# Where a tensor engine's queue takes up its streamed products: 27 moved into mLSTM's rows and scores, 31 taken from the RG-LRU scan, and smaller moves elsewhere

## The chip, the cores and the metric

The kernel runs on one core of a Trainium2 chip. The metric is the device time of one execution in microseconds, the median of several runs. The core's engines run side by side, each in the order of its own instruction queue: TensorE (PE in the rows) for matrix products, VectorE (DVE), ScalarE (ACT), GpSimd (POOL) and SyncE (SP), which here issues most of the DMAs. They wait for one another on semaphores.

## The reference

One inference step of two layers over 256 prompt tokens and 8 decoded ones (264 columns), width 1024, in float32. Each layer is a mixer and a feed-forward part (dense SwiGLU in layer 0, the top 2 of 8 experts in layer 1), each with a residual and a layer norm. The mixer:

```
def _mixer(x, st, p, l):
    u = x @ p['w_in'][l] + p['b_in'][l]
    (rw, mqk, mv, mo, mi, mf, gq, gk, gv, gg, ga, rx, ry, gates) = _split(u, IN_SIZES)
    ...
    o_a = _rwkv7(rw, ...)      # per-token delta rule, 4 heads of 64
    o_b = _mlstm(mqk, mv, mo, mi, mf, ...)   # chunkwise matrix memory, running-max stabiliser
    o_c = _gla(gq, gk, gv, gg, ga, ...)      # gated linear attention
    o_d = _rglru(rx, ry, ...)                # conv, gates, associative scan
    up = jnp.einsum('blgc,gcd->blgd', branches, p['w_branch'][l])
    gate = jax.nn.sigmoid(gates.reshape(B, L, N_BRANCH, D))
    merged = jnp.einsum('blgd,blgd->bld', gate, up)
    out = merged @ p['w_out'][l]
```

`w_in` has 26 tiles of 128 columns for the branches' inputs (u tiles) and 32 for the merge gates; the up projections (`w_branch`) are 32 output tiles of two products each.

## The kernel before, in words

In a mixer each of the three working engines has two kinds of work. The *head* is the chain of the four branches, written out in the order RG-LRU (rg), mLSTM (ml), GLA (gl), RWKV-7 (rw); its products write the PSUM tensor mW. The *stream* is a Python generator (`streamed`, one for each engine) that gives out, one piece at a time, the work that all branches share. Its products write the four banks of the PSUM tensor mA in turn.

The stream's order is the list STREAM: 13 pairs of u tiles, then for each branch four pairs of gate tiles, with the up projections of a finished branch and the products of the decoded tokens' states ("tails", such as `ml.dvb`) between them. On PE a piece is one product, 1414 in a layer: the first two pairs of u tiles are plain float32 products (8 for a tile), the later tiles are 24 products in fp32r, from a rounded weight (hi) and the remainder (lo); up projections and tails are plain. On ACT a piece is half of a weight's rounding (L969), the copy of a tile with its bias or tanh (L975, L982), or a step of a tail such as `n1root` (the Ln and Exp of mLSTM's head norm, L931 and L933): 121 in a layer. On DVE it is half of a weight's remainder (L1565), the product of a gate and an up tile (L1578), the sum of two branches (L1584), or a step of a tail: 140 in a layer.

`fill(point)` gives out as many pieces as the engine's table (PE_FILL, ACT_FILL, DVE_FILL) has for that point:

```
def fill(point):
    for _ in range(table.get(point, 0)):
        next(work)
```

On PE and ACT a point stands ahead of the wait of the same name, as in

```
fill("rw.ops")
pe.wait_ge(*dve_of.at("rw.ops", l))
```

so its pieces cover that wait; on DVE the points named link1, link2, ... lie between an instruction and the wait for its own result. What the points don't give out comes at the end ("rest"). The order of the stream is the same on all engines and in both layers; only how far it has come at each point of the head is set by the tables. A piece carries its own waits: a product waits for the remainders of its weight (`w.lo`) and for its bank to be emptied by the piece four tiles back, a remainder for the rounding, a rounding for the weight's DMA and its place. Both layers run the same tables.

Points in the order of PE's head: loads9, (alpha), rg.conv, (gates), rg1, rg2, ml.qk, (transposes), ml.rows, ml.dec_rows, (spread), ml.gcol, then the scores: logd0, logd1, qk0, logd2, logd3 (each head's logd is four products, two of them of 4 rows; the scores' products have 64 rows), kw3, ml.abs, ml.h, ml.cout, gl.ops, gl.turned, gl.attn, gl.state, gl.y, rw.wa, rw.g, rw.ops, rw.turned, and for each half g of the RWKV chain again, bk, l, p2, p4, p8, q2, et, e (three), wt, z, s, z, s; then rw.y1, n0.sq, rest.

Of the kernel before, what the change touches and what calls it, by code (L numbers as in the profile page):

```python
# [72 lines left out]
def gate_behind(tail):  # L73
# [18 lines left out]

PE_FILL = {"loads9": 24, "rg.conv": 114, "rg1": 450, "ml.gcol": 14, "ml.kw3": 7, "ml.abs": 1, "ml.h": 52,
    "ml.cout": 54, "gl.turned": 4, "gl.attn": 17, "gl.state": 32, "gl.y": 44, "rw.wa": 13, "rw.ops": 91,
# [4 lines left out]
ACT_FILL = {"u.tile5": 13, "rg.gates": 5, "rg.loga": 16, "rg.gelu_in": 1, "rg.var": 1, "ml.conv": 14, "ml.rows": 3,  # L101
    "ml.logd0": 2, "ml.num": 1, "gl.cum": 4, "gl.state": 10, "rw.mixed": 3, "rw.wa": 1, "rw.g": 3, "rw.cum": 4,
    "rw.p20": 16, "rw.p80": 3, "rw.wt0": 3, "rw.p21": 5, "rw.et1": 2, "rw.wt1": 3, "rw.state3": 1, "n0.centred": 3,
    "n0.var": 1}
DVE_FILL = {"u.tile1": 2, "u.tile5": 4, "link2": 1, "link3": 1, "lg.exp": 2, "link6": 1, "link7": 1, "link9": 1,
    "link10": 1, "link14": 1, "link15": 1, "link19": 1, "rg.exp": 1, "link21": 1, "link22": 1, "link23": 1, "rg1": 1,
    "link25": 1, "link26": 1, "link27": 1, "link28": 1, "ml.qk0": 5, "ml.qk1": 1, "ml.emb": 2, "link30": 1,
    "link31": 1, "ml.c": 3, "link34": 1, "gl.og": 1, "link35": 2, "gl.exp": 1, "gl.turn": 5, "gl.attn": 2,
# [5 lines left out]


PAIR = 6 * FC
# [212 lines left out]
def program(nc, A, O):  # L329
    with ExitStack() as ctx:  # L330
# [448 lines left out]
        def filler(work, table):  # L779
# [4 lines that stand above are left out]
                if point == "rest":  # L784
                    for _ in work:
                        pass
            return fill
# [103 lines left out]
        def _(act):  # L891
# [23 lines left out]
            for l in range(DEPTH):  # L915
# [73 lines left out]

                fill = filler(streamed(), ACT_FILL)  # L990

# [386 lines left out]
        def _(dve):  # L1378
# [229 lines left out]
            for l in range(DEPTH):  # L1608
                layer[0] = l
                fill = filler(streamed(), DVE_FILL)  # L1610
                links[0], between[0] = 0, fill
# [614 lines left out]
        def _(pe):  # L2226
# [52 lines left out]
            for l in range(DEPTH):  # L2279
# [73 lines left out]
                def streamed():  # L2353

                    n = up = 0
                    for item in STREAM:
                        if item[0] in ("u", "gate"):
                            w = of_pair[l, n]
                            kind, i0 = ("u", 2 * n) if item[0] == "u" else ("gate", 2 * n - NU)
                            if n < PLAIN:  # L2360
                                yield from plain_pair(kind, f"{kind}.tile", l, i0, w, xs)
                            else:
                                if n == PLAIN:
                                    pe.wait_ge(x_lo, 6 * l + 2)
                                for q in range(2):
                                    yield from split_tile(kind, l, i0 + q, w, q, f"{kind}.tile")
                            n += 1
                            continue
                        if item[0] == "tail":
                            yield from tail_of(item[1])  # L2370
                            continue
                        _, g, q2 = item
                        w = of_up[l, g]
                        if q2 == 0:
                            pe.wait_ge(*w.landed)
                            pe.wait_ge(*dve_of.at({RG: "rg.out", ML: "mt.branch", GL: "gt.branch", RW: "rw.branch"}[g], l))
                        wb = w.raw.rearrange("p (k n) -> p k n", k=2)
                        for q in range(2):
                            f = P * (2 * q2 + q)
                            yield from tile("up", l, up, [wb[:, k, f:f + P] for k in range(2)],  # L2380
                                            [BRANCH[g][:, k, :] for k in range(2)], "mg.up")
                            up += 1

                fill = filler(streamed(), PE_FILL)

# [518 lines left out]
```

## Time and profile before

| | us |
|---|---|
| median of 3 runs (lowest, highest) | 1759.38 (1758.04, 1766.01) |
| the profiled execution, its own time | 1759.09 |
| its span, first to last instruction | 1757.3 |
| PE busy | 1695.5 |
| DVE busy | 1367.3 |
| ACT busy | 938.8 |

The span is the time between the first and the last instruction of the profiled execution; 1.8 us of its time lie outside. Busy time of PE is modelled, because products are pipelined. In the span, the mixer of layer 0 takes the time from 9 us (first product) to 316 us (last up projection), the mixer of layer 1 that from 557 us to 866 us; feed-forward parts and experts fill the rest.

### The profile page before, as it was taken

The page shows a single profiled execution, that of the slowest core. Times are in us where ns is not written, and L with a number is a line of the kernel's source. Part 1 is how long each engine was busy: PE and PEld are TensorE (multiplying, and loading weights), DVE is VectorE, ACT ScalarE, POOL GpSimd, SP SyncE. Part 2 cuts the span into 40 slices and gives each one's busy share as a digit, 9 for nine tenths or more (in the row PEclk, how much of TensorE's full clock was granted, in tenths as well). Part 3 has the DMA queues.
Part 4 walks back from the last instruction along what each step waited for, and adds up shares of the span by engine and source line. Part 5 has one row for each costly group of instructions (what it writes and reads, how often), then busy time and mean ns, then how long its engine had stood idle before and what let it go on. Part 6 is the DMA issues. An engine that isn't in the chain of part 4 may idle for free.

```text
span 1757.3 us, 27695 instructions
## 1 busy us (share of the span) xinstructions
PE 1695.5 (96%) x10755; PEld 1435.7 (82%) x10755; DVE 1367.3 (78%) x1696; ACT 938.8 (53%) x984; POOL 15.2 (1%) x32
## 2 busy tenths in 40 slices
PE   7998999999999999899999999999999999999996
PEld 6977888899998987697867778787877878787885
DVE  4867775575564877776578989898998989898995
ACT  4534423244333552442426677766777777776773
POOL 1000000000001000000000000000000000000000
PEclk9989999999999999999999999999999999999998
DMA  7523223355552543231727899898998989898970
GB/s 274 193 99 119 92 97 135 135 201 175 186 192 87 172 154 95 104 133 62 285 100 290 343 342 354 326 346 324 358 340 336 355 327 350 328 359 332 355 291 25
DMA packets 59602, 402.80 MB, mean 229 GB/s; under 512 B 8704, under 2 KB 9376, under 8 KB 11600
## 3 DMA queue, kind: packets, MB, share of 16 engines
q1 hardware_dynamic: 54432, 393.60, 60.5%
q0 software_dynamic: 1600, 3.97, 0.7%
q10 hardware_dynamic: 3440, 3.41, 0.6%
q8 instruction: 91, 1.49, 0.3%
q14 instruction: 39, 0.32, 0.0%
HBM read 396.47 MB, written 4.49 MB: 228 GB/s over the span
## 4 chain that ended last, share of the span: by engine, by line
PE 85%; DVE 10%; ACT 2%; issue 1%; DMA 1%; POOL 0%; DVEq 0%; ACTq 0%; SPq 0%; POOLq 0%
PE mA L2228 56%; PE mW L2228 27%; DVE slots_rounded L1565 1%; PE mA L2136 1%; DVE SCR L1406 1%; PE mW L2231 1%; DMA slots<-in_w_in_dram 0%; DVE V L1992 0%; PE mW L2113 0%; DVE SCR L1720 0%; DVE SQ L1968 0%; DVE BIG L1789 0%; DVE SQ L1971 0%; DVE SCR L1408 0%; DMA small<-in_m_dram 0%
## 5 line engine op out<-in xcount | busy, mean ns | idle before, releaser
L1191 DVE TENSOR_TENSOR ring_low<-ring,WH 128x2048 fp32r<-128x2048 f32 x216 | 490.6, 2288 | 39.8 <-ACT WH L798 39.2
L798 ACT ACTIVATE WH<-ring 128x2048 fp32r<-128x2048 f32 x212 | 405.9, 1920 | 123.4 <-PE mA L2228 76.9
L2228 PE MATMUL mA<-XH,slots_rounded 128*128 128x264 f32 x1696 | 362.4, 290 | 3.4 <-DVE SCR L1481 2.8
L2228 PEld LDWEIGHTS mA<-XH,slots_rounded 128*128 128x128 f32 x1696 | 277.8, 189 | 11.6 <-issue 5.7
L2228 PE MATMUL mA<-WH,XEH 128*128 128x512 f32 x704 | 281.4, 400 | 2.2 <-issue 2.2
L2228 PE MATMUL mA<-WH,XEL 128*128 128x512 f32 x704 | 275.7, 392 | 0.0
L2228 PE MATMUL mA<-ring_low,XEH 128*128 128x512 f32 x584 | 230.0, 394 | 0.0
L2228 PE MATMUL mA<-XL,slots_rounded 128*128 128x264 f32 x672 | 192.6, 287 | 0.0
L2228 PEld LDWEIGHTS mA<-WH,XEH 128*128 128x128 f32 x704 | 132.5, 188 | 35.0 <-issue 4.6
L2228 PEld LDWEIGHTS mA<-WH,XEL 128*128 128x128 f32 x704 | 132.7, 188 | 32.4
L1191 DVE TENSOR_TENSOR more_low<-more_ring,WH 128x2048 fp32r<-128x2048 f32 x48 | 109.9, 2289 | 30.4 <-ACT WH L798 30.4
L2228 PEld LDWEIGHTS mA<-XL,slots_rounded 128*128 128x128 f32 x672 | 126.7, 189 | 3.3 <-issue 2.2
L2228 PEld LDWEIGHTS mA<-ring_low,XEH 128*128 128x128 f32 x584 | 109.8, 188 | 22.7
L982 ACT ACTIVATE BIG<-mA,half 128x264 f32<-128x264 f32 x64 | 30.8, 481 | 179.1 <-PE mA L2228 179.1
L2228 PE MATMUL mA<-BIG,slots 128*128 128x264 f32 x512 | 121.9, 388 | 3.4 <-DVE BIG L1584 2.5
L2228 PE MATMUL mW<-WH,HEH 128*128 128x512 f32 x352 | 117.5, 415 | 0.0
L798 ACT ACTIVATE WH<-more_ring 128x2048 fp32r<-128x2048 f32 x48 | 92.0, 1920 | 47.3 <-PE mA L2228 45.2
L2228 PEld LDWEIGHTS mA<-BIG,slots 128*128 128x128 f32 x512 | 94.2, 190 | 19.3 <-DVE BIG L1584 3.4
L2228 PE MATMUL mW<-WH,HEL 128*128 128x512 f32 x352 | 110.0, 393 | 0.0
L1565 DVE TENSOR_TENSOR slots_rounded<-slots,slots_rounded 128x1024 fp32r<-128x1024 f32 x84 | 100.3, 1220 | 6.7 <-ACT slots_rounded L969 5.6
L1157 ACT ACTIVATE FWH<-slots 128x2048 fp32r<-128x2048 f32 x34 | 65.2, 1922 | 73.5 <-PE mA L2228 46.3
L969 ACT ACTIVATE slots_rounded<-slots 128x1024 fp32r<-128x1024 f32 x84 | 84.5, 1052 | 14.6 <-DMA slots<-in_w_in_dram 11.0
(453 smaller groups left out, 2946.5 us busy)
## 6 DMA issues: line engine op xcount, KB each, us to landing
ring<-in_moe_dram SPq DMA_DIRECT2D x216, 1024.0 KB, 4.9
slots<-in_w_in_dram SPq DMA_DIRECT2D x58, 1024.0 KB, 4.9
more_ring<-in_moe_dram SPq DMA_DIRECT2D x48, 1024.0 KB, 4.9
slots<-in_ffn_up_dram SPq DMA_DIRECT2D x22, 1024.0 KB, 5.0
slots<-in_ffn_down_dram SPq DMA_DIRECT2D x12, 1024.0 KB, 4.8
slots<-in_w_branch_dram SPq DMA_DIRECT2D x8, 1024.0 KB, 5.0
slots<-in_w_out_dram SPq DMA_DIRECT2D x8, 1024.0 KB, 4.9
con<-in_const_dram SPq DMA_DIRECT2D x1, 1314.5 KB, 14.1
```

The costliest lines, as they stand in the source:

```text
L798: nact.activation(WH[:, HI_SLOT[j % PAIR], :], expert_slot(j), ACT.Copy).then_inc(weights_hi, 1)
L969: nact.activation(halves_of(w.rounded, half), halves_of(w.raw, half), ACT.Copy).then_inc(hi_done, 1)
L982: nact.activation(GT[:, gate % GR, :], acc("gate", l, gate), ACT.Tanh, scale=0.5, bias=hc("bgate", KT * item[1] + 2 * item[2] + q))\
L1157: nact.activation(w.rounded, w.raw, ACT.Copy).then_inc(hi_done, 2)
L1191: v.tensor_tensor(expert_low(j), expert_slot(j), WH[:, HI_SLOT[j % PAIR], :].bitcast(F32), ALU.subtract)\
L1406: v.scalar_tensor_tensor(dst[:, i, back:TP], src[:, i, 0:TP - back], pc(w, 4 * i + 3 - back), dst[:, i, back:TP], MUL, ADD)
L1565: v.tensor_tensor(halves_of(w.low, half), halves_of(w.raw, half), halves_of(w.rounded, half).bitcast(F32), SUB).then_inc(lo_done, 1)
L2136: ins = nc.tensor.transpose(mA[:, 2 + b, P * q:P * q + P], HT[:, b, P * q:P * q + P], C("ident"))
L2228: return nc.tensor.matmul(out, w, x, start=start, stop=stop, skip_group_check=True)
L2231: return nc.tensor.transpose(out, x, C("ident", n, n))
```

## The change

Only the three tables change. In PE's table the sums of the points rise from 1328 to 1356 of the 1414 pieces (rest falls from 86 to 58); ACT's stays 118 and DVE's 128.

```diff
-PE_FILL = {"loads9": 24, "rg.conv": 114, "rg1": 450, "ml.gcol": 14, "ml.kw3": 7, "ml.abs": 1, "ml.h": 52,
-    "ml.cout": 54, "gl.turned": 4, "gl.attn": 17, "gl.state": 32, "gl.y": 44, "rw.wa": 13, "rw.ops": 91,
-    "rw.turned": 118, "rw.bk0": 11, "rw.l0": 29, "rw.p20": 11, "rw.p40": 5, "rw.p80": 5, "rw.q20": 17, "rw.et0": 8,
-    "rw.e0": 8, "rw.e1": 8, "rw.e2": 5, "rw.wt0": 2, "rw.s0": 1, "rw.z1": 1, "rw.s1": 1, "rw.again1": 1,
-    "rw.bk1": 24, "rw.l1": 25, "rw.p21": 3, "rw.p41": 2, "rw.p81": 14, "rw.q21": 16, "rw.et1": 8, "rw.e3": 8,
-    "rw.e4": 4, "rw.e5": 3, "rw.wt1": 5, "rw.s2": 22, "rw.z3": 6, "rw.s3": 6, "rw.y1": 6, "n0.sq": 28}
-ACT_FILL = {"u.tile5": 13, "rg.gates": 5, "rg.loga": 16, "rg.gelu_in": 1, "rg.var": 1, "ml.conv": 14, "ml.rows": 3,
-    "ml.logd0": 2, "ml.num": 1, "gl.cum": 4, "gl.state": 10, "rw.mixed": 3, "rw.wa": 1, "rw.g": 3, "rw.cum": 4,
-    "rw.p20": 16, "rw.p80": 3, "rw.wt0": 3, "rw.p21": 5, "rw.et1": 2, "rw.wt1": 3, "rw.state3": 1, "n0.centred": 3,
-    "n0.var": 1}
-DVE_FILL = {"u.tile1": 2, "u.tile5": 4, "link2": 1, "link3": 1, "lg.exp": 2, "link6": 1, "link7": 1, "link9": 1,
-    "link10": 1, "link14": 1, "link15": 1, "link19": 1, "rg.exp": 1, "link21": 1, "link22": 1, "link23": 1, "rg1": 1,
-    "link25": 1, "link26": 1, "link27": 1, "link28": 1, "ml.qk0": 5, "ml.qk1": 1, "ml.emb": 2, "link30": 1,
-    "link31": 1, "ml.c": 3, "link34": 1, "gl.og": 1, "link35": 2, "gl.exp": 1, "gl.turn": 5, "gl.attn": 2,
-    "gl.kv": 2, "u.tile25": 1, "link40": 1, "state_out": 2, "link41": 1, "link42": 1, "link43": 1,
-    "rw.ksum": 1, "rw.ksqrt": 3, "link44": 4, "link45": 1, "rw.exp": 3, "link46": 1, "link47": 1,
-    "rw.turn": 12, "rw.bk0": 5, "rw.l0": 4, "rw.p40": 1, "rw.p80": 1, "rw.q0": 3, "rw.et0": 2, "rw.e0": 1,
-    "rw.e1": 1, "rw.z0": 2, "rw.s0": 1, "rw.bk1": 3, "rw.l1": 2, "rw.p41": 5, "rw.p81": 2, "rw.q1": 2, "rw.e5": 1,
-    "rw.z2": 4, "n0.var": 2}
+PE_FILL = {"loads9": 34, "rg.conv": 108, "rg1": 419, "ml.gcol": 11, "ml.kw3": 1, "ml.abs": 1, "ml.h": 52,
+    "ml.cout": 16, "gl.turned": 4, "gl.attn": 12, "gl.state": 31, "gl.y": 46, "rw.wa": 14, "rw.ops": 98,
+    "rw.turned": 103, "rw.bk0": 15, "rw.l0": 16, "rw.p20": 15, "rw.p40": 18, "rw.p80": 7, "rw.et0": 16, "rw.e0": 8,
+    "rw.e1": 15, "rw.e2": 2, "rw.s0": 1, "rw.z1": 1, "rw.s1": 1, "rw.again1": 1, "rw.bk1": 17, "rw.l1": 31,
+    "rw.p21": 4, "rw.p41": 5, "rw.p81": 13, "rw.q21": 9, "rw.et1": 9, "rw.e3": 12, "rw.e4": 4, "rw.e5": 3,
+    "rw.wt1": 17, "rw.s2": 19, "rw.z3": 6, "rw.s3": 8, "rw.y1": 6, "n0.sq": 45, "gl.ops": 39, "ml.qk": 14,
+    "ml.dec_rows": 8, "ml.qk0": 4, "rw.z0": 2, "rw.again0": 5, "rg2": 8, "ml.rows": 1, "ml.logd2": 1}
+ACT_FILL = {"u.tile5": 13, "rg.gates": 5, "rg.loga": 15, "rg.gelu_in": 1, "rg.var": 2, "ml.conv": 14, "gl.cum": 1,
+    "gl.state": 8, "rw.mixed": 4, "rw.wa": 1, "rw.g": 2, "rw.cum": 3, "rw.p20": 18, "rw.p80": 4, "rw.wt0": 1,
+    "rw.p21": 6, "rw.et1": 2, "rw.wt1": 4, "n0.centred": 3, "n0.var": 2, "ml.logd2": 1, "u.tile19": 6, "ml.logd1": 2}
+DVE_FILL = {"u.tile5": 4, "link2": 1, "lg.exp": 2, "link6": 1, "link7": 1, "link15": 1, "rg.exp": 2, "link21": 1,
+    "link25": 3, "link27": 1, "link28": 1, "ml.qk0": 5, "ml.qk1": 1, "ml.emb": 2, "link30": 1, "link31": 1,
+    "ml.c": 3, "link34": 1, "link35": 3, "gl.exp": 1, "gl.turn": 5, "gl.attn": 2, "gl.kv": 2, "u.tile25": 1,
+    "link40": 1, "link41": 1, "link42": 1, "link43": 1, "rw.ksum": 1, "rw.ksqrt": 3, "link44": 3, "rw.exp": 4,
+    "link47": 1, "rw.turn": 12, "rw.bk0": 4, "rw.l0": 2, "rw.p40": 4, "rw.et0": 4, "rw.e1": 2, "rw.z0": 1,
+    "rw.s0": 2, "rw.bk1": 3, "rw.l1": 1, "rw.p41": 6, "rw.p81": 2, "rw.z2": 4, "n0.var": 2, "loads9": 2, "ml.qk2": 1,
+    "rw.e4": 2, "rw.lora": 2, "link8": 1, "link4": 1, "rw.bonus": 2, "ml.exps": 1, "rw.y1": 1, "link11": 1,
+    "rw.e2": 2, "rg.tanh": 1}

```

## Rows read from the trace of the kernel before

**Rows 1.** The page: totals by engine, 40 slices, and the chain's share by engine.
```profile
PE 1695.5 (96%) x10755; PEld 1435.7 (82%) x10755; DVE 1367.3 (78%) x1696; ACT 938.8 (53%) x984; POOL 15.2 (1%) x32
...
PEclk9989999999999999999999999999999999999998
...
PE 85%; DVE 10%; ACT 2%; issue 1%; DMA 1%; POOL 0%; DVEq 0%; ACTq 0%; SPq 0%; POOLq 0%
```

**Rows 2.** Waits of PE, whole span: us in total, times, longest us.
```profile
PE mW L2228 <- DVE SCR L1807: 4.1, 2, 2.1
...
PE mW L2228 <- ACT SCR L1075: 2.8, 2, 1.4
...
PE mA L2228 <- DVE SCR L1511: 2.4, 2, 1.2
PE mW L2231 <- DVE SCR L1697: 2.3, 2, 1.2
...
PE mW L2231 <- DVE SCR L1844: 2.2, 2, 1.1
...
PE mW L2228 <- DMA small<-in_m_dram: 1.6, 1, 1.6
...
PE mW L2228 <- DVE SCR L1859: 1.1, 2, 0.5
...
PE mA L2228 <- ACT SQ L931: 0.8, 2, 0.4
PE mW L2228 <- DVE SCR L1408: 0.7, 2, 0.3
```

**Rows 3.** Windows: length, busy time of each engine (x instructions), granted clock, DMA.
```profile
97.50:129.70 32.20, 31.65 (x187) 23.17 (x187) 17.34 (x32) 8.76 (x17) 0.00 (x0) 0.84 0.14 44
645.46:679.19 33.73, 33.18 (x186) 24.18 (x186) 17.34 (x32) 8.70 (x17) 0.00 (x0) 0.80 0.14 42
...
105.46:115.70 10.24, 10.24 (x35) 7.00 (x32) 4.54 (x13) 1.69 (x6) 0.00 (x0) 0.50 0.00 0
...
651.59:665.24 13.65, 13.65 (x45) 9.43 (x46) 4.64 (x13) 2.48 (x8) 0.00 (x0) 0.50 0.00 0
173.73:177.14 3.41, 1.28 (x5) 0.83 (x6) 3.31 (x6) 1.06 (x1) 0.00 (x0) 1.00 0.62 245
177.14:180.55 3.41, 3.41 (x5) 1.35 (x6) 1.49 (x4) 2.79 (x4) 0.00 (x0) 0.50 0.00 0
```

**Rows 4.** Timeline of PE, layer 0: start, us, instruction, idle before it.
```profile
39.68 2.05 PE L2228 MATMUL mW<-SCR,rgw 128*128 128x264 f32 x8 [0.32 <-DVE SCR L1408]
...
97.50 0.33 PE L2231 MATMUL mW<-con,BIG 128*128 128x128 f32 x1 [1.16 <-DVE SCR L1697]
...
166.93 2.05 PE L2228 MATMUL mA<-BIG,slots 128*128 128x264 f32 x8 [0.43 <-ACT SQ L931]
...
242.57 1.09 PE L2228 MATMUL mW<-SQ 64*64 64x128 f32 x16
```

**Rows 5.** Timeline of DVE, layer 0.
```profile
93.22 1.21 DVE L1565 TENSOR_TENSOR slots_rounded<-slots,slots_rounded 128x1024 fp32r<-128x1024 f32 x1
...
190.57 0.69 DVE L1835 TENSOR_TENSOR SCR<-SCR,BIG 128x512 f32<-128x512 f32 x1 [1.33 <-ACT BIG L1092]
...
231.59 0.42 DVE L1873 TENSOR_TENSOR SQ<-SQ,mW 128x256 f32<-128x256 f32 x1 [1.05 <-PE mW L2228]
...
240.04 1.23 DVE L1535 TENSOR_TENSOR SCR<-SCR 128x1024 f32<-128x1024 f32 x1
...
243.78 0.69 DVE L1882 TENSOR_TENSOR SQ<-mW,BIG 128x512 f32<-128x512 f32 x1 [1.56 <-PE mW L2228]
...
309.08 0.43 DVE L1578 SCALAR_TENSOR_TENSOR V<-BIG,mA 128x264 f32<-128x264 f32 x1 [3.20 <-PE mA L2228]
```

**Rows 6.** Timeline of ACT, layer 0.
```profile
166.18 0.70 ACT L931 ACTIVATE SQ<-mA,con 128x528 f32<-128x528 f32 x1
...
284.71 0.39 ACT L1110 ACTIVATE SCR<-mW 128x256 f32<-128x256 f32 x1 [0.96 <-PE mW L2231]
```

## The prediction

> **What bounds the kernel now.** I read the page first. PE is busy 96% of the span, DVE 78%, and the chain that ended last lies on PE for 85% of it [rows 1]. The change adds and removes no product, so PE's work stays. Two things can change: the time that PE waits, and the clock at which it works. Next I read PE's waits. The mixers' waits come in twos of equal length, one for each layer; this is what to look for, since both layers run the same tables [rows 2]. The largest that the tables touch are 2.1 us for rw.rk (L1807), 1.4 for rw.wa (L1075), 1.2 for gl.dv (L1511), 1.2 for ml.qk (L1697), 1.1 for rw.ops (L1844), and one of 1.6 for layer 1's small loads. Last I read the clock: it falls only inside the mixers, apart from two short places in the experts' beginning and at the end [rows 1]. The windows around the falls show 0.50, the lower of the two levels (1.2 GHz), for 10.24 us in mLSTM's scores of layer 0, 13.65 us in those of layer 1, and 3.41 us behind rw.bonus [rows 3].
>
> **How a move is priced.** A streamed fp32r product takes 0.121 us of PE: 450 of them lie between the gates' products, which end at 41.73, and the wait ahead of the transposes, which begins at 97.50 - 1.16 = 96.34 [rows 4]. A plain one takes 2.05 / 4 = about 0.5 us (four products are the eight records of that row [rows 4]). A remainder on DVE takes 1.21 us [rows 5]. A moved product costs nothing by itself; it pays where it fills a wait, and it costs where its old point is left with less cover than the latency behind it.
>
> **What is gained.** I counted how far each stream has come at each point under both tables.
> - loads9, 24 to 34: PE has eight more plain products (4 us) ahead of the wait for the small loads. Layer 1's 1.6 us goes; the alpha product comes later, but its reader on DVE has two remainders put ahead of it in exchange. Gain 1.6, once.
> - rg.conv: the stream stands 4 products (0.5 us) further there, against a wait of 0.32 to 0.35 [rows 2, 4]. Gain 0.65 for both layers.
> - ml.qk: DVE has done 24 instead of 26 remainders when it ends ml.qk (minus 2.4 us). One of the earlier ones (link8 in place of link9) now stands in front of a 0.4 us instruction while it waits for ACT, so I take 1.9. PE itself comes 0.9 us earlier (5 products fewer, and the wait before). The 1.16 us becomes about 0.2. Gain 1.0 a layer.
> - rw.ops: ACT's copy of gate tile 11 and the rounding of weight 20 now come behind the exponentials rw.exp. DVE waits 1.33 us for these (L1092) in the chain to rw.ops [rows 5]; the wait goes, PE brings 5 more products too, and PE's 1.09 us goes with it [rows 2]. Gain 1.1 a layer.
> - From gl.state to gl.dvb the chain on DVE sets the time. gl.attn and gl.state give up five pieces and get a wait of 0.65; gl.y's longer cover returns it. On ACT n1root moves behind the tanh of rw.wa: that chain is 3 us shorter, and the wait of 1.4 goes, but up tile 6, which waited 0.43 us for L931's bank [rows 4], now waits some 2.5, and DVE waits for n1root at link41 anyway, so rw.rk is not earlier. The up tile 7 moved behind rw.bonus fills the wait for gl.dv. I count 0.3 a layer.
>
> Sum: 1.6 + 0.65 + 2.0 + 2.2 + 0.6 = 7.05 us.
>
> **What is lost.**
> - ml.gcol, 14 to 11: DVE's four copies took as long as 14 products; 3 fewer leave 0.25 a layer. Bounds 0 and 0.36.
> - ml.kw3, 7 to 1: without six products only the 512-column tail product (1.1 us) covers DVE's 1.9 us of ml.sd and ml.kw: 0.7 at the full clock, nothing at the half one, where that product takes twice as long. I take 0.35 a layer.
> - rw.q20, 17 to 0: nothing covers DVE's sum, 0.42 us [rows 5] and its two handovers: 0.55. rw.wt0, 2 to 0: nothing covers ACT's copy, 0.39 us [rows 6]: 0.5.
> - rw.e1 and rw.e2: DVE's steps rw:dx and rw:DSdec, each as long as L1535's 1.23 us [rows 5], move to rw.e2, where PE has two plain products. DVE needs 2.45 us and L1882's 0.69 [rows 5]; PE covers it with the step's own product group, 1.09 us [rows 4], and 1.0. That leaves 1.0.
> - rw.bk1, 24 to 17: the wait for L1859 was 0.54 already [rows 2]; seven products fewer make it 1.4, so 0.85. rw.e4 gets two steps on DVE, 0.15.
> - n0: rw.y1 stands 11 products further and n0.sq has 17 more, so rw.branch comes 28 products (3.4 us) later in PE's order, 2.9 after the lag of ACT's table load is used. Its slack was 3.20 us, DVE's idle time ahead of the first RW up tile, less the tile's own 1.0 [rows 5]: 0.7 is lost.
>
> A layer: 0.25 + 0.35 + 0.55 + 0.5 + 1.0 + 0.85 + 0.15 + 0.7 = 4.35, both 8.7 us.
>
> **The sum.** 8.7 - 7.05 = 1.65 us longer. From the profiled execution's own 1759.09 us (span 1757.3) that is 1760.7; the median shown is 0.3 above that execution, so 1761.0. Bounds of the small terms: if the new gaps are half as long as I have them, the change is 2.7 us faster; if the gains are half, 5.2 us slower.
>
> **The clock**, which the sum leaves alone. In the scores PE shows no idle time at all (busy 10.24 of 10.24 us), and yet the clock is at 0.50 [rows 3]. What stood before the fall there were products of 4 and of 64 rows. Behind rw.bonus it fell after a stretch with PE busy 1.28 of 3.41 us [rows 3]. The price: from the transposes to mLSTM's last products, the same work takes 32.20 us in layer 0 and 33.73 in layer 1, with 3.41 us more of the low clock: 1.53 / 3.41 = 0.45 us for each us at the lower level [rows 3]. The new points put 14 + 1 + 8 products among the transposes, where the clock was high, and only 5 into the 9.5 us of scores (4 at qk0, 1 at logd2), 0.6 us of full products. I take that as too little to change the level.
>
> The Trainium skill ("TensorE: Matmul & The Clock Gate", Part 1) says that idle gaps between bursts are what sends the clock down, and activity what brings it back. By that rule the five products in the scores would give nothing, since no gap stands there, and the new gaps of the RWKV chain would be the danger. The trace disagrees for the scores: it fell there without a gap.
>
> **The rivals.**
> 1. *The products in the scores hold the clock up.* For it: full fp32r products are what surrounds every other part of the mixers, where the clock stays up. Against it: 5 products in 9.5 us. Both layers held: (10.24 + 13.65) x 0.45 = 10.8 us less, 1750.2; with one rise in the middle or one layer held, about 5 less, 1756.
> 2. *The wait for n1.log sends the clock down for longer* (slower). Place: up tile 6 inside rw.wa's cover, 2.5 us idle where 0.43 was, then 2.3 at rw.rk, with only about 3 us of work between. It decides if these two are in the trace and the low clock runs from there past gl.dvb. For it: the fall behind rw.bonus came out of a stretch that was 2.1 us idle [rows 3]. Price: some 10 us more at the lower level in each layer, 4.5 us each, 9 in all: 1770.
> 3. *The new gaps are covered after all*, because DVE and ACT run ahead of where I have them, and only the waits go: 7.05 less, 1752.3.
> 4. *The moves do nothing that can be measured*: each gap that is closed opens behind the next wait on the same DVE chain, 1759.4. It ends in the same class as the forecast.
>
> **Chances.** The forecast and rival 4, which it shades into, 0.64; rival 1 in full 0.08 and in part 0.12; rival 2 0.08; rival 3 0.08. What can be told from no change is 0.5%, 8.8 us: below 1750.6 and above 1768.2. Faster: rival 1 in full and a little of the others, 0.13. Slower: rival 2 and a little for larger gaps in the RWKV chain, 0.10. Same 0.77. The range from 1752 to 1768 leaves out rival 1 in full and rival 2; the likeliest case's own range is 1756 to 1765, from the bounds above.
>
> **What would show it.** Right: PE's waits for the small loads, for L1697, L1408 and L1844 gone or under 0.3; new ones of 0.5 for L1873, 0.5 for L1110, 1.0 for L1882, 1.4 for L1859, 0.7 for L1907, and one of 2 us or more for L931 in place of that for L1075. The clock in the scores at 0.50 for some 10 to 14 us again. Wrong: a clock of 1.00 through the scores, or a low stretch that begins near the wait for L931 and outlasts gl.dvb. What would make the sum wrong without either: an order on DVE or ACT whose handovers I have misjudged by a product or two, above all between rw.l0 and rw.z0, where five new covers follow one another.

## The result, and the profile after

| | runs | median us (lowest, highest) |
|---|---|---|
| before | 16 | 1760.91 (1755.4, 1766.01) |
| after | 16 | 1767.02 (1762.29, 1777.01) |

The ratio is 1.0037, with a 95% interval of 1.0025 to 1.0050: the change makes the kernel 0.37% slower; the medians lie 6.1 us apart. That is inside the 0.5% that the prediction called no change and inside its range, though outside the likeliest case's own (1756 to 1765).

The profiled execution of the changed kernel took 1776.5 us, one of the longest of its runs. The page's totals and chain, beside [rows 1]:

```profile
span 1774.7 us, 27703 instructions
PE 1714.5 (97%) x10755; PEld 1451.5 (82%) x10755; DVE 1369.1 (77%) x1696; ACT 937.3 (53%) x984; POOL 15.2 (1%) x32
...
PEclk9988999999999998899998999999999999999998
...
PE 90%; DVE 7%; ACT 1%; issue 1%; DMA 0%; DVEq 0%; ACTq 0%; SPq 0%
```

PE has the same 10755 instructions and is busy 19 us longer; DVE and ACT are within 2 us of before. The same products took longer: there are more 8s in the clock's row. PE's waits in the changed kernel, beside [rows 2] (us in total, times, longest; the change's code is one line shorter, so L1858 here is L1859 before, and the other numbers likewise):

```profile
PE mA L2227 <- DVE SCR L1521: 4.7, 2, 2.4
PE mA L2227 <- ACT SQ L930: 4.1, 2, 2.1
PE mA L2227 <- issue: 4.0, 4, 1.3
...
PE mW L2227 <- DVE SCR L1858: 2.8, 2, 1.4
...
PE mW L2227 <- DVE V L1900: 1.6, 2, 0.8
...
PE mW L2227 <- DVE SCR L1771: 1.4, 2, 0.7
PE mW L2230 <- DVE SQ L1881: 1.3, 2, 0.7
PE mW L2227 <- DVE SQ L1872: 1.2, 2, 0.6
...
PE mA L2227 <- ACT SCR L1109: 0.9, 2, 0.5
```

The waits of [rows 2] for the small loads and for L1408, L1697, L1807, L1075, L1511 and L1844 are all gone; those above took their place. (In the row of "issue", which names no releaser, two of the four are 0.73 us ahead of the first RW up tile.) I add the waits of the two mixers in the timeline of PE, without the first load's and the two of 1.26 us for L1584, which every kernel here has: 25.4 us before, 24.3 after. So the waits do not explain a slower kernel.

The clock accounts for most of it. In the windows around the places where it fell (columns as in [rows 3]):

```profile
102.30:119.40 17.10, 17.10 (x56) 10.71 (x57) 5.15 (x17) 4.10 (x10) 0.00 (x0) 0.50 0.19 62
153.50:156.90 3.40, 2.72 (x25) 2.05 (x24) 0.61 (x2) 0.64 (x1) 0.00 (x0) 1.00 0.21 71
156.90:163.70 6.80, 6.80 (x25) 5.43 (x24) 2.62 (x4) 2.37 (x3) 0.00 (x0) 0.50 0.42 135
...
174.00:180.80 6.80, 6.80 (x16) 4.34 (x15) 4.98 (x11) 2.54 (x4) 0.00 (x0) 0.50 0.00 0
191.00:194.40 3.40, 1.05 (x4) 0.30 (x2) 3.26 (x10) 2.13 (x6) 0.00 (x0) 1.00 0.68 270
194.40:197.80 3.40, 3.40 (x10) 2.15 (x9) 3.37 (x8) 1.90 (x3) 0.00 (x0) 0.51 0.00 0
...
658.70:675.80 17.10, 17.10 (x58) 10.70 (x59) 5.12 (x17) 4.07 (x10) 0.00 (x0) 0.50 0.19 62
713.30:720.10 6.80, 6.80 (x25) 5.43 (x24) 2.63 (x4) 2.37 (x3) 0.00 (x0) 0.50 0.42 134
730.40:737.20 6.80, 6.80 (x16) 4.34 (x15) 4.98 (x11) 2.53 (x4) 0.00 (x0) 0.50 0.00 0
750.80:754.20 3.40, 3.40 (x10) 2.15 (x9) 3.37 (x8) 1.90 (x3) 0.00 (x0) 0.50 0.00 0
```

The scores are at the lower level for 17.1 us in each layer, where they were for 10.24 and 13.65 [rows 3]. Three falls stand in both layers of this trace behind waits: at 156.90, behind PE's new wait at gl.state; at 174.00, behind the one for n1.log; at 194.40, behind the one for gl.dy's operand (L1521). Before, only one of 3.41 us a layer stood in this stretch [rows 3]. So 27 us more of the lower level stand here, 2 x (6.8 + 6.8 + 3.4) against 2 x 3.4, and 10 us more in the scores. The rows of the timeline that hold these waits:

```profile
154.20 4.72 PE L2227 MATMUL mW<-SCR 128*64 128x128 f32 x32 [0.68 <-DVE SCR L1771]
...
173.67 1.87 PE L2227 MATMUL mA<-BIG,slots 128*128 128x264 f32 x4 [2.06 <-ACT SQ L930]
...
193.71 1.38 PE L2227 MATMUL mA<-SCR,con 128*128 128x512 f32 x2 [2.35 <-DVE SCR L1521]
```

The lower level is half speed, so the time spent at it is 2 x (1 - mean granted clock) x span. The two profiled executions have mean clocks of 0.985 and 0.973: 53 and 96 us. At the prediction's price of 0.45 us for each, the 43 us more are 19 us, less 1.1 of waits 18; the spans differ by 17.4. This execution is an extreme one: the mean of the changed kernel's 16 runs is 68 us at the lower level, not 96.

Every run comes with its mean clock. Over the 108 runs of the kernel before that were taken beside the experiments, the time at the lower level goes from 35 to 71 us and the time from 1750.4 to 1768.2 (for a run, its time stands for the span in the formula). The slope is 0.45 us per us (standard error 0.02) at a correlation of 0.93. So the price holds for the kernel before, and a time can be split: 0.45 times the us at the lower level, and the rest, called **time at equal clock** below. For the other kernels the price is lower: within the 152 runs of the changed kernel and the twelve experiments the slope is 0.36 (0.01), within the changed kernel's own 16 it is 0.34. The differences at equal clock are therefore good to 1 or 2 us where the lower level differs by 10 us or more.

### The profile page after: what moved, and what is told of

It is laid out like the page before. It is cut to its first block, busy times and chain, and to the rows that moved or that the text cites. A ratio compares the mean times of both kernels' runs of the same rounds, so it can differ in the third digit from the quotient of the medians.

```text
span 1774.7 us, 27703 instructions
## 1 busy us (share of the span) xinstructions
PE 1714.5 (97%) x10755; PEld 1451.5 (82%) x10755; DVE 1369.1 (77%) x1696; ACT 937.3 (53%) x984; POOL 15.2 (1%) x32
## 3 DMA queue, kind: packets, MB, share of 16 engines
q10 hardware_dynamic: 3440, 3.41, 0.5%
## 4 chain that ended last, share of the span: by engine, by line
PE 90%; DVE 7%; ACT 1%; issue 1%; DMA 0%; DVEq 0%; ACTq 0%; SPq 0%
PE mA L2227 60%; PE mW L2227 27%; PE mA L2135 1%; DVE slots_rounded L1564 1%; PE mW L2230 0%; DMA slots<-in_w_in_dram 0%; DVE V L1991 0%; PE mW L2112 0%; DVE SCR L1719 0%; DVE SQ L1967 0%; ACT X L1138 0%; DVE SCR L1771 0%; DVE SQ L1881 0%; DVE SQ L1970 0%; PE mW L2091 0%
## 5 line engine op out<-in xcount | busy, mean ns | idle before, releaser
L2227 PE MATMUL mA<-XH,slots_rounded 128*128 128x264 f32 x1696 | 367.6, 292 | 3.4 <-DVE SCR L1480 2.8
L2227 PE MATMUL mA<-BIG,slots 128*128 128x264 f32 x512 | 126.5, 400 | 9.0 <-ACT SQ L930 4.1
```

The costliest lines, as they stand in the source:

```text
L2227: return nc.tensor.matmul(out, w, x, start=start, stop=stop, skip_group_check=True)
```

## The experiments

The tables were divided at points that both have, by how far each stream has come; each kernel takes whole stretches from one table or the other. Part 1 runs to ml.kw3, the end of mLSTM's scores, part 2 from there to rw.ops (with GLA and RWKV's beginning), part 3 from rw.turned to the end. "Waits" are those of PE in the mixers, added up as above; "low" is the mean of all runs' us at the lower level (standard errors 1.3 to 3.4, before 0.9); the last column is the mean time less 0.45 x low. The ratio is to the runs of the kernel before on the same chip; the experiments ran on four chips, where the kernel before had 54 us at the lower level (parts 1, 2, 3 and n1root back), 51 (parts 1 and 2, the halves of part 3, more in scores), 53 (the two with an old half, none in scores) and 49 (gap closed).

| kernel | runs | median us | ratio to before (95%) | waits | low | at equal clock |
|---|---|---|---|---|---|---|
| before | 108 | 1760.4 | | 25.4 | 52 | 1736.4 |
| after | 16 | 1767.0 | 1.0037 (1.0025, 1.0050) | 24.3 | 68 | 1736.8 |
| part 1 alone | 10 | 1754.0 | 0.9968 (0.9953, 0.9983) | 18.8 | 58 | 1728.5 |
| part 2 alone | 12 | 1760.5 | 1.0001 (0.9984, 1.0018) | 22.4 | 64 | 1732.5 |
| part 3 alone | 6 | 1771.0 | 1.0058 (1.0040, 1.0076) | 31.5 | 60 | 1743.3 |
| n1root back | 12 | 1768.3 | 1.0035 (1.0019, 1.0052) | 27.2 | 68 | 1736.8 |
| parts 1 and 2 | 12 | 1751.8 | 0.9958 (0.9940, 0.9976) | 20.5 | 50 | 1728.6 |
| part 3, first half | 12 | 1763.3 | 1.0020 (0.9999, 1.0041) | 29.2 | 50 | 1740.4 |
| part 3, second half | 12 | 1763.9 | 1.0027 (1.0006, 1.0047) | 30.4 | 54 | 1739.7 |
| part 1, more in scores | 12 | 1761.8 | 1.0017 (1.0000, 1.0034) | 30.0 | 46 | 1741.1 |
| after, old second half | 12 | 1761.2 | 0.9991 (0.9974, 1.0008) | 19.6 | 65 | 1731.9 |
| after, old first half | 12 | 1758.5 | 0.9988 (0.9966, 1.0011) | 25.2 | 61 | 1731.7 |
| parts 1, 2, none in scores | 12 | 1754.3 | 0.9962 (0.9944, 0.9979) | 19.2 | 60 | 1727.3 |
| after, gap closed | 12 | 1763.8 | 1.0035 (1.0012, 1.0058) | 26.3 | 60 | 1737.1 |

The two independent columns, waits of one trace and time at equal clock of all runs, move together (correlation 0.95 over the 14 kernels): against the kernel before, part 1 has -6.6 and -7.9, part 3 +6.1 and +6.9, parts 1 and 2 -4.9 and -7.8. They are not the same thing: "after, old first half" has -0.2 and -4.7. A wait also shrinks where the lower level stretches the work ahead of it, as shown for L1521 further down.

**Part 1 alone** (PE's points to mLSTM's scores, and ACT's and DVE's of the same stretch):

```diff
-"loads9": 24, "rg.conv": 114, "rg1": 450, "ml.gcol": 14, "ml.kw3": 7, "ml.h": 52,
+"loads9": 34, "rg.conv": 108, "rg1": 419, "rg2": 8, "ml.qk": 14, "ml.rows": 1, "ml.dec_rows": 8,
+"ml.gcol": 11, "ml.qk0": 4, "ml.logd2": 1, "ml.kw3": 1, "ml.h": 52,
```

> The kernel before with the new tables up to the end of mLSTM's scores only (all three engines). In the trace of the changed kernel the waits for the small loads, L1408 and L1697 are gone: 1.5 us in layer 0 and 3.1 in layer 1. Theory 'waits' (the time follows PE's waits): 4.6 us faster than before. Theory 'clock' (what the waits give back is lost at the lower level of the clock): the low stretch in the scores gets longer than the 10.24 and 13.65 us of before, 17 us in each layer as in the changed kernel, which is 10 us more at 0.45 us each, so the same as before within 2 us, mean granted clock lower by 0.002 to 0.004. Rival 'the products in the scores hold the clock up': up to 10 us faster.

Measured: 0.32% faster, as theory 'waits' had it. The waits for the small loads, for L1408 and L1697 are gone, and the one for L1844 is 0.6 instead of 1.1 already.

**Part 2 alone:**

```diff
-"ml.cout": 54, "gl.turned": 4, "gl.attn": 17, "gl.state": 32, "gl.y": 44, "rw.wa": 13, "rw.ops": 91,
+"ml.cout": 16, "gl.ops": 39, "gl.turned": 4, "gl.attn": 12, "gl.state": 31, "gl.y": 46, "rw.wa": 14, "rw.ops": 98,
```

> The kernel before with the new tables of GLA and of RWKV's head up to rw.exp only, n1root behind the tanh of rw.wa among them. 'Waits': those of gl.state, n1.log and gt.dq come (0.7, 2.1, 2.4 us), those of rw.lora, rw.wa, rw.rk, gl.dv and rw.ops go, 2.4 us a layer in all: 4.8 us faster. 'Clock': a low stretch near the wait for L931 in each layer that begins before rw.bonus, 3 to 10 us more at the lower level a layer: 3 us faster to 4 us slower.

Measured: no difference, inside the range of theory 'clock'. It waits 3 us less than the kernel before and has 12 us more of the lower level (10 us more than its own chip's runs of the kernel before), 5.4 us. The low stretch near the wait for L931 is 6.8 us a layer in its trace.

**Part 3 alone:**

```diff
-"rw.turned": 118, "rw.bk0": 11, "rw.l0": 29, "rw.p20": 11, "rw.p40": 5, "rw.p80": 5, "rw.q20": 17, ...
+"rw.turned": 108, "rw.again0": 5, "rw.bk0": 15, "rw.l0": 16, "rw.p20": 15, "rw.p40": 18, "rw.p80": 7, ...
```

> The kernel before with the new tables from rw.turned to the end of the mixer only (its PE points sum to 1356, as in the change). 'Waits': L1873, L1882, L1110, L1859, L1901 and the branch add 4.1 us a layer: 8 us slower. 'Clock' adds little here, since fp32r products surround each gap: also 8 us slower, with a mean granted clock as before. If the gaps are hidden anyway: within 2 us of before.

Measured: 0.58% slower, and the losses predicted from rw.turned on stand in its waits (lines one higher than before):

```profile
PE mW L2229 <- DVE SCR L1860: 2.8, 2, 1.4
...
PE mW L2229 <- DVE V L1902: 1.6, 2, 0.8
...
PE mW L2232 <- DVE SQ L1883: 1.3, 2, 0.7
PE mW L2229 <- DVE SQ L1874: 1.2, 2, 0.6
...
PE mA L2229 <- ACT SCR L1111: 0.9, 2, 0.5
```

**n1root back:** the whole change, with ACT's n1root put ahead of the tanh of rw.wa again, which is what rival 2 blames.

```diff
-"rw.wa": 1, "rw.g": 2,
+"rw.wa": 2, "rw.g": 1,
```

> The changed kernel with one piece of ACT's stream moved back: n1root stands ahead of the tanh of rw.wa (rw.wa 2, rw.g 1). 'Clock': PE's 2.1 us wait for L931 shrinks to about 0.4, that for rw.wa comes back (1 to 1.4), the two idle stretches no longer stand together, and the clock falls later or for a shorter time: 2 to 5 us faster than the changed kernel. 'Waits': idle time stays about the same (2.1 against 0.4 + 1.4), so no difference to the changed kernel beyond 1 us: 6 us slower than before.

Measured: nothing moves, neither the time nor the clock, as theory 'waits' had it. This kernel also repeats the clock's part of the result beside the kernel before on one chip: 68 us at the lower level against 54 (difference 14, standard error 2.7). The wait for L932 (L931 before) shrinks to 0.4, and rw.wa's is 2.3 instead:

```profile
PE mW L2229 <- ACT SCR L1076: 4.6, 2, 2.3
...
PE mW L2229 <- DVE SCR L1808: 3.1, 2, 2.0
...
PE mA L2229 <- ACT SQ L932: 0.7, 2, 0.4
```

So this wait is handed along the chain, and it is not the one cause of the slower clock.

**Parts 1 and 2 together**, with the old table from rw.turned on:

```diff
 (parts 1 and 2 as above)
-"rw.turned": 103, ..., "n0.sq": 45
+"rw.turned": 113, ..., "n0.sq": 28
```

> The change without its last part: new tables up to rw.exp, the old ones from rw.turned on. If the three parts add up: 0.997 x 1.000 = 0.997 of before, 5 to 6 us faster, waits as in the changed kernel up to rw.ops and none of those from L1873 on. If the wait for n1.log and the earlier gains disturb each other through the clock (a longer stretch at the lower level than in either part alone): 0 to 3 us faster only.

Measured: 0.42% faster than before, the fastest of all; against the changed kernel only part 3 differs, 16.2 us in the means. Of these, 8.2 remain at equal clock; the other 8 are the clock, 18 us less at the lower level. The two waits that the prediction had put one behind the other stand in its trace, 2.0 for n1.log and 2.2 for rw.rk:

```profile
PE mW L2229 <- DVE SCR L1808: 4.3, 2, 2.2
PE mA L2229 <- ACT SQ L932: 4.1, 2, 2.0
```

The low stretch behind them is 3.4 us in each layer, as before the change.

**The halves of part 3**, alone (cut ahead of rw.s0):

```diff
 first half:  "rw.turned": 108, "rw.again0": 5, ..., "rw.z0": 2, then the old table
 second half: the old table, then "rw.bk1": 17, "rw.l1": 31, ..., "n0.sq": 45
```

> The kernel before with the new tables of the first half of the RWKV chain only (rw.turned to rw.z0, all three engines). 'Waits': L1873 0.59, L1882 0.67, L1110 0.47 in each layer, 3.5 us slower in all. My own steps for them were 0.55, 1.0 and 0.5. If the chain is not PE's bound here: no difference.

> The kernel before with the new tables from rw.s0 to the end of the mixer only (rw.bk1 17, rw.wt1 17, n0.sq 45 among them). 'Waits': L1859 from 0.54 to 1.40, L1901 0.82 and the branch 0.73 in each layer, 4.8 us slower in all. Rival: n0.sq's 17 products cover something that the trace does not show as a wait, then 3 us slower or less.

Measured: 0.20% and 0.27% slower, together 0.47% where part 3 alone has 0.58%; each has its own waits. Part 3's loss is spread over both.

**The whole change with one half taken back:**

```diff
 old second half: the change to "rw.z0": 2, then the old table
 old first half:  the change to "rw.ops": 98, the old table to the first half's end, then the change
```

> The changed kernel with its last piece taken back: the new tables up to the first half's rw.z0, the old ones from rw.s0 to the end. Theory A (each half of the RWKV chain costs by its own waits, +0.20% and +0.27% alone, and the parts add up): parts 1 and 2 gave -0.42%, so this is -0.22% +- 0.15%, near 1756.5 us beside 1760.5, and PE's waits for rw.bk1 (1.4) and ahead of the first RW up tile (0.73) are gone while those for rw.q20, rw.e2 and rw.wt0 stay. Theory B (the three parts together lose through the clock what no part loses alone): the mean granted clock stays near the changed kernel's 0.981 and the time is 1762 us or more.

> The changed kernel with the first half of its RWKV chain taken back: the new tables up to rw.ops, the old ones from rw.turned to the first half's rw.z0, the new ones from rw.s0 to the end. Theory A (parts add up): -0.42% + 0.27% = -0.15% +- 0.15%, near 1758 us, without the waits for rw.q20, rw.e2 and rw.wt0. Theory B (the loss through the clock comes only when all parts stand together, at either half): clock near 0.981 and 1762 us or more; if one of the two kernels is near 0.985 and the other near 0.981, the loss through the clock belongs to the half that is left in the slow one.

Measured: at equal clock each is 5 us shorter than the changed kernel, as theory A has it. (For the old first half that is not seen in the waits of its trace, 25.2 against 24.3.) But the first kernel has 65 us at the lower level, not 50, and so loses what it gained: its median, 1761.2, is nearer theory B's 1762 than A's 1756.5, though the interval of its ratio still holds A's 0.22%. The second has 61 us, and its time is within A's range. Parts 1 and 2 had 50 and the first half 50, yet together they have 65 (difference 14, standard error 3.7, of which the chips' own difference is 2). Part 1 alone had 58 and part 2 alone 64, and together 50. The clock does not add up by parts. Time at equal clock does within 2 us from parts 1 and 2 onwards, but not these two themselves: alone -7.9 and -3.9, together -7.8. Of the waits of part 2's trace, rw.rk's is missing behind a low stretch of 6.8 us, and it is back in that of parts 1 and 2.

**More products in the scores:** part 1 with 24 products moved from ml.h to ml.logd1, logd2 and logd3.

```diff
-"ml.logd2": 1, "ml.h": 52,
+"ml.logd1": 8, "ml.logd2": 9, "ml.logd3": 8, "ml.h": 28,
```

(ACT's table gives out three pieces earlier, at ml.logd1, so that the banks come free.)

> Part 1 of the change, with 24 more products in the scores (8 each at logd1, logd2, logd3), taken from ml.h, and four pieces of ACT's stream ahead of them. If products of full height hold the clock up there: the low stretch in the scores goes to 3.4 us or none, 5 to 8 us faster than part 1, that is 1746 to 1749. If only their number in front of a wait counts and the clock falls as before: the wait for ml.h grows by up to 2.9 us a layer, 0 to 6 us slower than part 1. DVE's 4.7 us wait for mt.dvb also gets shorter, which moves the chain behind it earlier: up to 2 us a layer faster in either case.

Measured: the lower level falls by 12 us against part 1 (9 us when each is set against its own chip's runs of the kernel before, standard error 3), to the lowest of all, and yet its time is 8 us longer. In the windows the clock is up in the middle of layer 0's scores:

```profile
108.20:111.60 3.40, 3.40 (x17) 2.86 (x15) 2.04 (x8) 0.53 (x2) 0.00 (x0) 0.51 0.02 5
111.60:118.50 6.90, 6.03 (x34) 4.18 (x33) 2.16 (x5) 1.46 (x4) 0.00 (x0) 0.99 0.00 0
118.50:125.30 6.80, 5.92 (x35) 3.74 (x35) 3.09 (x5) 0.67 (x2) 0.00 (x0) 0.50 0.00 0
```

and in layer 1's no low stretch is left in the scores. This one trace does not show that the 24 products did it. The trace of part 3's first half, whose scores have the old tables and no product added, has 3.4 us at the lower level in layer 0's scores and none in layer 1's:

```profile
104.00:121.00 17.00, 17.00 (x106) 11.64 (x105) 7.37 (x16) 4.21 (x11) 0.00 (x0) 0.90 0.19 63
650.00:667.00 17.00, 16.85 (x107) 10.72 (x106) 8.00 (x21) 4.54 (x11) 0.00 (x0) 1.00 0.19 63
```

The waits took the gain back: ml.h lost its cover and has 2.0 (L1722), the scores' end 1.6 (L1716), and the banks of the stream 0.7 and 0.6 (L976, L983), since ACT could not follow.

```profile
PE mW L2229 <- DVE V L1722: 4.0, 2, 2.0
PE mW L2229 <- DVE SCR L1716: 3.1, 2, 1.6
...
PE mA L2229 <- ACT BIG L976: 1.3, 2, 0.7
PE mA L2229 <- ACT BIG L983: 1.2, 2, 0.6
```

**No products in the scores:** parts 1 and 2, the five given out at ml.kw3.

```diff
-"ml.qk0": 4, "ml.logd2": 1, "ml.kw3": 1,
+"ml.kw3": 6,
```

> The fastest mix so far (new tables to rw.ops, old behind it, 1751.8 us) without the five products in mLSTM's scores: the four ahead of the first q k product and the one ahead of the third decay product are given out at ml.kw3 instead. Theory A (the five are too few for the clock; only the cover ahead of L1807 counts): the wait behind ml.kw3 is covered by six products instead of one, so the time is the same or up to 1 us shorter, 1751 to 1752.5 us, and layer 0's low stretch in the scores is as long as in the kernel before, about 10 us. Theory B (the five raise the clock in the middle of the scores, as the short rise at 107.7 us in layer 0 would have it): the mean clock falls from 0.9856 towards 0.984 and the time rises by 2 to 4 us, to 1754 to 1756.

Measured: the time at the lower level rises by 10 us (50 to 60, standard error 2.1), worth 4.4 us; at equal clock the kernel is 1.3 us shorter. The medians, 2.5 us apart, have the sign that theory B gives, but the two ran on different chips. Each against its own chip's runs of the kernel before, the rise is 8 us (standard error 3) and the ratios are 0.9962 and 0.9958, which are not to be told apart. The traces do not settle it either: the scores of both layers together are at the lower level for 24 us without the five and for 17 with them in parts 1 and 2, but for 34 with them in the changed kernel, and for 3 to 31 us in the five kernels with the old tables there. Whether five products help the clock stays open.

**Gap closed:** the whole change with six products, 0.73 us, moved to gl.state from gl.y, against PE's wait of 0.68.

```diff
-"gl.state": 31, "gl.y": 46,
+"gl.state": 37, "gl.y": 40,
```

> The whole change with six products moved forward: gl.state gives out 37 instead of 31, gl.y 40 instead of 46. Six products are 0.73 us, as long as the 0.68 us for which PE waits at gl.state (L1771), ahead of the 32 records of 64 columns' height that follow it. Theory A (in the changed kernel it is this gap, new with the change, that lets the clock fall inside those products: 6.8 us at the lower level behind it in both layers of its trace): the wait is gone, no low stretch begins there in the trace, the mean granted clock is 0.984 or more, and the time is 1759 to 1763 us. Theory B (the gap has no part in the clock; the clock falls with the stretch of small products or by where in time the execution stands): the clock stays at 0.981 +- 0.0015, and the time moves by the wait alone, 1765.5 to 1767 us, less if gl.y, whose cover is six products shorter, gets a wait.

Measured: the wait for L1771 is gone and no fall begins at gl.state:

```profile
151.00:154.50 3.50, 3.50 (x31) 3.50 (x30) 3.35 (x8) 0.48 (x1) 0.00 (x0) 1.00 0.41 160
154.50:161.00 6.50, 6.50 (x47) 4.97 (x45) 1.77 (x5) 2.90 (x4) 0.00 (x0) 1.00 0.62 187
168.30:171.70 3.40, 3.08 (x14) 2.70 (x12) 1.41 (x4) 3.32 (x7) 0.00 (x0) 0.50 0.00 0
```

But gl.y's shorter cover now leaves 1.5 for L1069, a fall begins behind that one, at 168.3, and the sum of waits is 2 us larger. The ratio to before is that of the changed kernel, 1.0035 against 1.0037. The mean clock, 0.983, lies between the theories' values (this chip's runs of the kernel before were at 0.986, 0.001 above the others). Theory A's sequence of gap, small products and fall is in the changed kernel's trace, in that with the old second half, and in layer 1 with n1root back; but the same gap of 0.7 us is followed by no fall in the traces of part 2, parts 1 and 2, none in scores and the old first half. A gain from closing this one gap is not shown, since the cover taken from gl.y opened a longer one, and how much of the clock belongs to it stays open.

## Why the prediction was right, and where it was wrong

**The sum of waits** was right in size: predicted +1.65 us, measured -1.1 in the trace and +0.4 at equal clock over all runs (+1.9 with the lower price of 0.36).

- Gained as predicted: 1.6 for the small loads, 0.65 at rg.conv, 1.16 a layer at ml.qk (predicted 1.0), 1.1 at rw.ops.
- Lost as predicted, a layer: rw.q20 0.59 (0.55), rw.wt0 0.47 (0.5), rw.bk1 1.41 (1.4), the first RW up tile 0.73 (0.7), gl.state 0.68 (0.65). rw.e2's was 0.67, where I had 1.0. No wait shows for ml.gcol and ml.kw3 (0.25 and 0.35), which stand where PE worked at half speed and covered more.
- n1.log: 2.06, predicted 2.5. The 2.3 for rw.rk, which I had behind it, is not in the changed kernel's trace, because the lower clock from 174.00 stretched PE's products over it; it is in that of parts 1 and 2.
- Missed: a wait of 0.82 for L1900 (rw.y, ahead of n0's mean), and the wait for L1521, 2.35 where 0.59 was. On DVE the chain to L1521 is as long as before: from the start of gl.dvb's product to the end of L1522 (L1521 after) it is 188.78 - 176.99 = 11.8 us before and 193.66 - 181.90 = 11.8 after. Only PE came to its end sooner, and that is the clock. Before, the low stretch of 177.14 to 180.55 lay over gl.dvb's product; after, it ends at 180.80, ahead of it. The same products, from gl.dvb's to the eight records ahead of the wait, start 9.32 us apart before (176.99, 186.31) and 7.52 after (181.90, 189.42), and the 1.8 us between them are the longer wait. So 3.5 of the 24.3 us of waits, both layers together, come from where the clock fell and not from the tables' cover: low time ahead of a wait is paid back in part by the wait.

```profile
176.99 3.67 PE L2228 MATMUL mA<-SCR,con 128*128 128x512 f32 x4 [1.18 <-DVE SCR L1511]
186.31 1.94 PE L2228 MATMUL mA<-BIG,slots 128*128 128x264 f32 x8
...
181.90 1.88 PE L2227 MATMUL mA<-SCR,con 128*128 128x512 f32 x4
189.42 1.94 PE L2227 MATMUL mA<-BIG,slots 128*128 128x264 f32 x8
```

**The step that failed is "the clock, which the sum leaves alone".** Its price was right for the kernel before, 0.45 against a slope of 0.45 over 108 runs, and too high for the others (0.36). Its quantity was not right: I took 0, and it was 16 us more at the lower level (68 against 52, standard error 3). That is 16 x 0.45 = 7.2 us, or 5.8 at the lower price, of the 7.7 us between the means. The range held, and so did "no change", only because the whole stayed below 8.8 us; the likeliest case's own range did not hold it. The sum, right by itself, had no part for it, and that the total still came out inside is in part luck. I also counted the clock as a single place in each layer, when in [rows 3] a wait of 2.1 us already stood ahead of a fall: a table that puts new waits ahead of narrow or plain products should have been given some us of the lower level.

**Rival 1**, the products in the scores, did not happen: the profiled scores were low for 17.1 us in both layers. Its mechanism is not refuted and not shown. The mean time at the lower level is 8 us (standard error 3) less with the five and 9 us (3) less with 24 more, set against each chip's own runs of the kernel before, but the traces of scores with the old tables vary by more than that.

**Rival 2**, a slower clock out of new waits: the right currency, not the place. Its place is in the trace (n1.log, 6.8 instead of 3.4 us, from 174.00 to 180.80 and so not past gl.dvb), but so are gl.state and L1521, and taking n1.log's wait away changed nothing. Nor does the length of the fall follow this wait: it is 6.8 us a layer in part 1's trace, where the wait is the old 0.4, and 3.4 in that of parts 1 and 2, where both of rival 2's waits stand. Of the 6 to 7 us that the clock took, no single wait was shown to be the cause. **Rival 3** did not happen: the gaps were not covered. **Rival 4** is refuted by the parts: their waits can be measured, 0.3% to 0.6%, and cancel in the whole.

What stays open is why the changed kernel spends more time at the lower level at all, and why that time does not add up by parts: 58 us with part 1, 64 with part 2, 50 with both, 50 with part 3's first half, 65 with all three.

The Trainium skill ("TensorE: Matmul & The Clock Gate", Part 1) has idle gaps between bursts as what sends the clock down. The falls behind 2.06 and 2.35 us of waiting come after idle time, as it says, though the 0.68 us at gl.state was followed by a fall in some traces and by none in others. Those in the scores do not, since PE is busy for 17.10 of 17.10 us there and for 3.29 of the 3.40 us ahead, from 98.90 to 102.30.

## What to carry to other kernels

Add up waits and the time at the lower clock separately, for every run: a table that moves cover can leave the first unchanged and lose by the second, and runs of one kernel differ by more in the second than most such edits gain. A change of many small moves should be tried in stretches: here its first two parts gave 0.42% and the third took back 0.6% alone and 0.8% behind them. A cover taken from one wait to save another, or to hold the clock, is repaid only if the old place had more than it needed.

## What the runs showed that I had not expected

The same code at the same inputs runs between 1750.4 and 1768.2 us, and a correlation of 0.93 with the time at the lower clock says where most of that spread is from. A place can fall in one execution and not in another: the change's 0.68 us wait at gl.state stands in the trace of parts 1 and 2 too, where the clock stayed up behind it. The same holds for stretches that no edit touched: with the old tables in the scores, layer 1's are at the lower level for 13.65 us in one trace and not at all in another. One trace of a kernel is therefore not enough to say what an edit did to the clock.
